# Bank-by-bank row maxima, and the first layer's modulation on TensorE in four column groups

## What was changed

Each bank of the maxima is now reduced by an instruction of its own, into `part_max`, as soon as its product is done, and a product of the next tile waits for its own bank alone; one small reduction at the head's end joins the 24 partial maxima. The maxima of GQA heads contract over 64 rows in place of 128 and wait for the high parts alone. The order of TensorE's work changes: the first maxima come one score step earlier, and the third block of values comes after the transposes. The 16 multiply-adds of a chunk leave VectorE: eight fp32 products with a 32-column weight, of which two columns are used, accumulate in four column groups of bank 7; ScalarE copies the bank out, and four products with a selection matrix add the groups up and transpose them.

```diff
@@ SyncE, order of a head's transfers
-                        sp.wait_ge(late_mac, (late_n(p, w) - 1) * MACS)
+                        sp.wait_ge(late_mac, (late_n(p, w) - 1) * DK)
...
+                    store_ctx(hh)
                     if not half:
                         load_ada(p, 1)
                     elif p + 1 < HEADS:
                         load_ada(p + 1, 0)
-                    store_ctx(hh)
@@ ScalarE
+                def mod_row(p, w):
+                    if has_late(l, p, w):
+                        act.wait_ge(late_mac, (late_n(p, w) + 1) * DK)
...
+                        nc.scalar.activation(ada_row[:, :], ps[:, TURN_BANK, :], ACT.Copy).then_inc(ada_row_done, 1)
...
                         ctx_out(y, opens)
-                        if not half:
-                            q_again(p)
                         if more:
                             highs(y + 1, p + half, half == 1, opens)
+                        mod_row(p - 1 + half, 1 - half)
                         if not opens:
                             out_pair(y - 1, l * HEADS + p - 1 + half, 1 - half)
                         exp_pair(y, half, 2, opens)
+                        if not half:
+                            q_again(p)
                         exp_pair(y, half, 3, opens)
@@ VectorE
-                def max_tile(y, t, first=False):
-                    dve.wait_ge(max_mm, y * MAX_TILES + t + 1)
-                    bank = MAX_BASES[t % 2 if first else 0]
-                    ins = nc.vector.tensor_reduce(neg_max[:, t:t + 1], ps[:, bank:bank + 3, 0:MAX_W], AX_XY, ALU.max,
-                                                  negate=True)
...
-                    ins.then_inc(max_done, 1)
+                def max_tile(y, t):
+                    for j in range(MAX_PIECES):
+                        dve.wait_ge(max_mm, y * (MAX_TILES * MAX_PIECES) + MAX_PIECES * t + j + 1)
...
+                        nc.vector.tensor_reduce(part_max[:, t, j:j + 1], ps[:, MAX_BANK + j, 0:MAX_W], AX_X, ALU.max)\
+                            .then_inc(max_done, 1)
+                def max_join(y):
+                    dve.wait_ge(max_done, y * MAX_STEPS + MAX_STEPS - 1)
+                    nc.vector.tensor_reduce(neg_max[:, 0:MAX_TILES], part_max[:, :, :], AX_X, ALU.max, negate=True)\
+                        .then_inc(max_done, 1)
...
-                def ada_sums(p, w, k0, k1):
...
                         ada_add(p - 1 + half, 1 - half)
-                        ada_sums(p, half, 0, 2)
                         for t in range(MAX_TILES):
                             if more:
                                 max_tile(y + 1, t)
-                            if t == 1:
-                                add_pair(y, half, 2, opens)
-                            if t == 2:
-                                add_pair(y, half, 3)
-                            if t == 5:
-                                add_pair(y, half, 4)
-                        ada_sums(p, half, 2, DK)
+                            if t in ADD_AFTER:                  # {2: 2, 4: 3, 5: 4}
+                                add_pair(y, half, ADD_AFTER[t], opens and t == 2)
+                        if more:
+                            max_join(y + 1)
@@ TensorE
-                        pe.wait_ge(q_high if half == 0 else q_low, y + 1)
+                        pe.wait_ge(q_high, y + 1)
                         pe.wait_ge(k_high, y + 1)
...
-                    q, k = (mq_hi, mk_hi) if half == 0 else (ga, ka)
+                    q, k = (mq_hi, mk_hi) if half == 0 else (ga[0:64], ka[0:64])
...
+                    for j in range(MAX_PIECES):
+                        if after_ada is not None and t == 0 and MAX_BANK + j == TURN_BANK:
+                            pe.wait_ge(late_ev, after_ada)
+                        if t:
+                            pe.wait_ge(max_done, y * MAX_STEPS + MAX_PIECES * (t - 1) + j + 1)
+                        nc.tensor.matmul(ps[:, MAX_BANK + j, 0:MAX_W], q[:, qs],
+                                         k[:, CTX + MAX_W * j:CTX + MAX_W * (j + 1)], start=True, stop=True)\
+                            .then_inc(max_mm, 1)
...
-                def ada_turn(p, w):
-                    pe.wait_ge(late_mac, (late_n(p, w) + 1) * MACS)
-                    turn(ada_acc[:, w], MAX_BANK).then_inc(late_mm, 1)
+                def mod_products(p, w):
+                    pe.wait_ge(late_loaded[w], p * 64)
+                    pe.wait_ge(pre_tab, 7)
+                    for k in range(DK):
+                        g = k % 4
+                        nc.tensor.matmul(ps[MOD_W * g:MOD_W * (g + 1), TURN_BANK, :], silu_pad[:, k, :],
+                                         ada_buf[:, w, k, :], start=(k < 4), stop=(k >= 4)).then_inc(late_mac, 1)
+                def mod_turn(p, w):
+                    pe.wait_ge(ada_row_done, ADA_PRE - ADA_DVE + late_n(p, w) + 1)
+                    settle(pe)
+                    for j in range(4):
+                        c0 = MAX_W + 2 * j
+                        ins = nc.tensor.matmul(ps[:, TURN_BANK, c0:c0 + 2], ada_row[:, j * P:(j + 1) * P],
+                                               mod_sel[:, :], start=True, stop=True)
+                    ins.then_inc(late_mm, 1)
...
                         values_ctx(y, p, half, opens)
+                        if ada:
+                            mod_products(*before)
                         if not opens:
                             values(y - 1, 1 - half, 2)
+                        score(2)
                         if ada:
-                            ada_turn(*before)
-                        score(2)
+                            mod_turn(*before)
+                        most(0)
                         score(3)
-                        most(0)
+                        most(1)
                         if not opens:
                             pair_sums(y - 1, 1 - half)
-                        most(1)
+                        most(2)
                         score(4)
-                        most(2)
+                        most(3)
                         values(y, half, 0, opens)
-                        most(3)
                         score(5)
                         most(4)
                         score(6)
                         most(5)
                         score(7)
                         most(6)
+                        most(7)
                         score(8)
-                        most(7)
-                        values(y, half, 1)
                         if more:
                             max_rows(y + 1)
+                        values(y, half, 1)
                         score(9)
```

More of the change, by code:

```diff
@@ L12 @@
 AX_X = mybir.AxisListType.X
-AX_XY = mybir.AxisListType.XY
 P = 128
@@ L171 @@
 PAIR_BUFS = 6
-OUT_BANK, MAX_BANK, MAX_W = 4, 5, 384
-MAX_BASES = (MAX_BANK, 0)
+ADD_AFTER = {2: 2, 4: 3, 5: 4}
+OUT_BANK, MAX_BANK, MAX_W, MAX_PIECES = 4, 5, 384, 3
+TURN_BANK = 7
+MOD_W = 32
+MAX_STEPS = MAX_TILES * MAX_PIECES + 1
 CONSTS = 7
@@ L290, in build @@
         o_n = place("o_n", [P, 2, 512], F32, ring_at + (RING + 3) * 4096)
+        ada_row = place("ada_row", [P, 512], F32, ring_at + (RING + 4) * 4096)
+        silu_pad = place("silu_pad", [P, DK, MOD_W], F32, ring_at + (RING + 4) * 4096 + 2048)
+        mod_sel = place("mod_sel", [P, 2], F32, ring_at + (RING + 4) * 4096 + 3072)
         wk = keep("wk", [P, 4, GW])
@@ L346, in build @@
         qst_g, p_first, p_c = phase(0, ("qst_g", [P, T], F32), ("p_first", [P, 2 * 512], F32), ("p_c", [P, CTX], F32))
-        qst_m, mq_hi, mq_lo, mk_hi, mk_lo, mv, ga, gb, ka, kb, gv, kst_g, neg_max, p_rest, sum_n = phase(
+        qst_m, mq_hi, mq_lo, mk_hi, mk_lo, mv, ga, gb, ka, kb, gv, kst_g, neg_max, part_max, p_rest, sum_n = phase(
             EVB, ("qst_m", [P, T], F32), ("mq_hi", [P, T], F32R), ("mq_lo", [P, T], F32R),
@@ L351, in build @@
             ("gv", [P, KT, P], F32), ("kst_g", [P, KEYS], F32),
-            ("neg_max", [P, 16], F32), ("p_rest", [P, PAIR_BUFS - 1, 2 * 512], F32), ("sum_n", [P, 512], F32))
+            ("neg_max", [P, 16], F32), ("part_max", [P, MAX_TILES, MAX_PIECES], F32), ("p_rest", [P, PAIR_BUFS - 1, 2 * 512], F32), ("sum_n", [P, 512], F32))
         p_acc = place("p_acc", [P, 2, 2 * 512], F32, rs_at)
@@ L1292, in q_again @@
                     nc.scalar.activation(gb[0:64, :], qst_g[0:64, :], ACT.Copy).then_inc(gb_done, 1)
+                def mod_row(p, w):
+                    if has_late(l, p, w):
+                        act.wait_ge(late_mac, (late_n(p, w) + 1) * DK)
+                        if not isinstance(p, int) or 2 * (p - 1) + w > 0:
+                            act.wait_ge(late_mm, late_n(p, w))
+                        nc.scalar.activation(ada_row[:, :], ps[:, TURN_BANK, :], ACT.Copy).then_inc(ada_row_done, 1)
                 def pair(p, first=False, last=False):
@@ L1320, in _ @@
                 pair(0, first=True)
-                with act.Fori(1, 5) as p:
+                pair(1)
```

(62 more changed lines are left out.)

## What the kernel has to compute

```python
def trunk_layer(x, mod, ...):
    shift1, scale1, gate1, shift2, scale2, gate2 = jnp.split(mod, 6, axis=-1)
    h = rms_norm(x, g1) * (1 + scale1) + shift1
    mix, new_ctx = token_mixers(h, ...)   # 6 MLA heads, Fourier mixing, 6 GQA heads
    x = x + gate1 * mix
    h = rms_norm(x, g2) * (1 + scale2) + shift2
    return x + gate2 * ((silu(h @ w_gate) * (h @ w_up)) @ w_down), new_ctx

def block_attention(q, k, v, scale):      # softmax attention; latent queries read
    s = einsum('bqhgd,bkhd->bhgqk', q, k) * scale      # cached and latent keys
    p = softmax(s, axis=-1)
    return einsum('bhgqk,bkhe->bqhge', p, v)
```

## The kernel as it stood

| what | value |
|---|---|
| median time | 3624.31 us |
| the profiled execution: its time, its span | 3630.11 us, 3628.3 us |
| busy share: TensorE, VectorE, ScalarE, GpSimd | 92%, 54%, 21%, 22% |
| 480 to 800 us (first layer's attention): VectorE busy | 279.17 us |
| 480 to 800 us: TensorE busy, granted clock | 251.63 us, 0.91 |
| 2300 to 2363 us (second layer's): VectorE, TensorE busy | 40.91 us, 56.31 us |
| 412 to 810 us: L1718, multiply-adds of the modulation | 114 of 748 ns, 80.5 us |
| 412 to 810 us: TensorE L2196 waiting for VectorE L1693 | 50.4 us in 8 waits |

### Profiler output for the unedited kernel

How to read it: one execution, slowest core, us unless ns; L and a number is a source line. 1 busy time by engine, 2 the same in 40 slices (tenths; PEclk the granted TensorE clock), 3 DMA queues, 4 the chain that set the end, 5 groups by cost and what they waited for, 6 DMA issues and landing times. The chain is left out here.

```text
span 3628.3 us, 48130 instructions
## 1 busy us (share of the span) xinstructions
PE 3330.1 (92%) x17912; PEld 2929.0 (81%) x17912; DVE 1968.0 (54%) x3040; ACT 751.8 (21%) x1163; POOL 797.9 (22%) x430
## 2 busy tenths in 40 slices
PE   7898887787989999999998988898899999999998
PEld 5887544445979999999988976455488999999998
DVE  7436588887175555555555455666625343334433
ACT  4212333333120000000023223444313000000001
POOL 1311112112222323222212111111221323223220
PEclk9998899899999999999999988999999999999999
DMA  5434523313111222221123335221120111111111
GB/s 189 135 106 121 164 75 111 87 51 91 44 58 59 66 73 66 72 69 58 59 57 99 132 103 142 56 59 45 52 81 27 47 41 46 35 46 45 36 35 52
DMA packets 306212, 271.26 MB, mean 75 GB/s; under 512 B 65778, under 2 KB 268292, under 8 KB 306100
## 3 DMA queue, kind: packets, MB, share of 16 engines
q1 hardware_dynamic: 277248, 234.28, 22.1%
q10 hardware_dynamic: 28852, 35.49, 2.7%
HBM read 221.81 MB, written 48.02 MB: 74 GB/s over the span
## 5 line engine op out<-in xcount | busy, mean ns | idle before, releaser
L1870 PE MATMUL ps<-h_hi,w_hi 128*128 128x384 f32 (+1 forms) x3072 | 1065.2, 347 | 48.4 <-DVE h_lo L1456 30.8
L1871 PE MATMUL ps<-h_lo,w_hi 128*128 128x384 f32 (+1 forms) x3072 | 1043.0, 340 | 0.0
L1872 PE MATMUL ps<-h_hi,w_lo 128*128 128x384 f32 (+1 forms) x3072 | 1042.3, 339 | 0.0
L1870 PEld LDWEIGHTS ps<-h_hi,w_hi 128*128 128x128 f32 (+1 forms) x3072 | 581.9, 189 | 68.1 <-issue 30.3
L1871 PEld LDWEIGHTS ps<-h_lo,w_hi 128*128 128x128 f32 (+1 forms) x3072 | 582.0, 189 | 11.6 <-issue 1.2
L1872 PEld LDWEIGHTS ps<-h_hi,w_lo 128*128 128x128 f32 (+1 forms) x3072 | 581.3, 189 | 3.2
L1791 DVE SCALAR_TENSOR_TENSOR x<-ps,lmod,x 128x384 f32<-128x384 f32 (+2 forms) x768 | 369.4, 512 | 334.9 <-PE ps L1872 334.8
L1829 DVE TENSOR_TENSOR wk<-ps,wk 128x384 f32<-128x384 f32 x132 | 73.5, 557 | 670.5 <-PE ps L1872 666.3
L1346 ACT ACTIVATE wk<-ps 128x384 f32<-128x384 f32 x132 | 64.9, 493 | 1481.2 <-PE ps L1872 1462.4
L1668 DVE TENSOR_REDUCE neg_max<-ps 128x1 f32<-128x1152 f32 x192 | 259.7, 1355 | 202.5 <-PE ps L2200 202.5
L1870 PE MATMUL ps<-act_hi,w_hi 128*128 128x384 f32 x1056 | 358.8, 340 | 0.0
(11 more groups left out here) (278 smaller groups left out, 4200.1 us busy)
## 6 DMA issues: line engine op xcount, KB each, us to landing
w_stage<-in_w_ffn_gate SPq DMA_DIRECT2D x44, 512.0 KB, 3.8
w_stage<-in_w_ffn_up SPq DMA_DIRECT2D x44, 512.0 KB, 3.7
w_stage<-in_w_ffn_down SPq DMA_DIRECT2D x44, 512.0 KB, 3.3
f_buf<-in_w_ada SPq DMA_DIRECT2D x176, 128.0 KB, 2.1
ada_buf<-in_w_ada SPq DMA_DIRECT2D x36, 512.0 KB, 6.1
s_in<-ev_p ACTq DMA_DIRECT2D x66, 192.0 KB, 2.0
w_stage<-in_w_in SPq DMA_DIRECT2D x24, 512.0 KB, 3.8
ada_w<-in_w_ada SPq DMA_DIRECT2D x4, 2048.0 KB, 18.2
```

What stands on the lines that cost most here:

```text
L1870: nc.tensor.matmul(out, wh, xh, start=first, stop=False)
L1871: nc.tensor.matmul(out, wh, xl, start=False, stop=False)
L1872: return nc.tensor.matmul(out, wl, xh, start=False, stop=last)
```

## On the chip

Faster: a run takes 0.67% less time than it did.

The kernel takes 3601.62 us after the change (median of 4 runs, 3597.24 to 3607.13) beside 3624.82 us before (4 runs): a ratio of 0.9933, with a 95% interval of 0.9916 to 0.9949. It is faster by 23 us where 64 us were forecast.

A forecast was written before the change was run, and what follows sets the result against it. VectorE was taken to bound the first-layer heads that carry a chunk of modulation. Gains of 60 us (modulation) and 10 us (maxima), less 5 us (first maxima), from 3624.82 us gave 3560 us, range 3532 to 3588.

The forecast's parts named there:

- 60 us of gain by the modulation: First-layer heads with a chunk: moving modulation from VectorE to TensorE returns about 60 of the 77 to 86 us it costs.
- 10 us by the maxima: Maxima reduced bank by bank: 10 us of gain over 24 heads, since nearly all the shortening is handed back.
- 5 us of loss for the first maxima of both layers: First maxima of both layers: 5 us of loss, because they alternated banks already.
- as estimated from two column groups that overlap: Modulation products on TensorE: eight cost 3.7 us at the pace of two column groups, about 1.9 us if four overlap.
- a phase of maxima 2 to 3 us shorter in each head: Maxima of each head: overlapped hand-over shortens the phase 2 to 3 us, counting three additions of exponentials and the join.
- The rival named in the forecast: Column groups run one after another (50 us) and dearer tile reductions lengthen 24 heads (55 us): 3650 us; slower had 0.04.

## Review

### Why the forecast was wrong

The forecast was 3560 us (3532 to 3588): 60 us of gain by the modulation, 10 us by the maxima, 5 us of loss for the first maxima of both layers. The kernel took 3601.62 us. The first term was right, and the second had the wrong sign.

**The modulation was priced right.** The forecast was that the first layer's nine heads with a chunk would gain some 60 us when 16 multiply-adds leave VectorE and eight products in four column groups, with a small turn, go to TensorE. With this part alone the kernel took 3566.17 us beside 3630.13 us, 64 us less, and a chunk costs a head 2.75 us in place of 9.63 us. In the trace of the changed kernel the products take 1.92 us, as estimated from two column groups that overlap, and the turn 0.95 us:

```profile
538.64 1.92 PE L2228 MATMUL ps<-ada_buf,silu_pad 128*32 128x512 f32 x16
540.50 2.79 PE L2181 MATMUL ps<-p_rest,gv 128*64 128x512 f32 x12
...
544.72 0.95 PE L2237 MATMUL ps<-mod_sel,ada_row 128*128 128x2 f32 x8
```

The Trainium skill's page "TensorEngine Tiling (Array Packing)", section "Theoretical Speedup", gives up to 2x for products of at most 64 columns and up to 4x for products of at most 32. The rows agree with that step: an instruction takes 0.12 us in four groups of 32 columns (1.92 us for 16), and 0.23 us in two groups of 64 (2.79 us for 12, the values right behind them).

Part of this gain is clock, which the forecast held in its difference of heads without naming it. Before the change the granted clock fell in eight heads of the first layer, where TensorE waited for the chunk: in one of them the wait of 5.82 us ended at 637.94 us, and the granted clock was 0.50, the 1.2 GHz level, from 637 to 643 us. With the modulation alone it fell within no head of that layer.

**The step that failed is the price of the maxima.** The forecast gave them 10 us of gain in all: a phase of maxima 2 to 3 us shorter in each head, nearly all of it handed back, because the values moved behind the transposes of the maxima stand before the last score step. Measured, the maxima as placed cost 35 us (3601.62 us against 3566.17 us with the modulation alone; 39 us by the ratios to the kernel before, 0.9933 and 0.9826). And the reason given is not the reason: with the values alone put back in front of the transposes the kernel took 3603.44 us. What the forecast put at nothing is the other move, of score step 8 (the last but one of ten) behind the last of the eight tiles of maxima: it left TensorE without work while VectorE did an addition of exponentials and the tile before.

**The main cause is the order of TensorE's work at a head's end.** With score step 8 put back between the last two tiles of the maxima and the values put back in front of the transposes, and everything else as changed, the kernel took 3546.02 us, 55.6 us less than as changed (59 us by the ratios, 0.9933 and 0.9771). VectorE sets two dates there. The last tile must wait until the banks of the one before are reduced: in a GQA head it starts 2.53 us after that one, in either order. And the transposes must wait for the last tile's reductions and for the join (the small reduction of the partial maxima). The old order has one piece of TensorE's work for each of the two waits, a score step for the first and the values for the second. The change took the score step to cover the second wait and sent the values behind the transposes, so the first wait is bare. With only the score step put back the second is bare instead, 1.17 us ahead of the transposes in a GQA head, and the time is 3599.33 us, the same as changed.

**A bare wait costs twice.** TensorE waits 0.74 us (MLA) or 1.16 us (GQA) ahead of the last tile, and its weight loads 0.28 us more before the second and before the third product of it. Behind that its clock falls to the lower level for about 4 us, over score step 8 and the transposes; in the changed kernel's trace this happened in 18 of the 22 heads that make maxima. The two costs can be read by setting each head, from transfer to transfer, beside the same head with the old end, where the clock fell within none. The three MLA heads without a fall took 1.43 to 1.47 us longer (32.72 us against 31.26 us in one) and the one such GQA head 1.10 us (30.05 against 28.95): that is the wait. With a fall, MLA heads took 2.98 to 3.08 us longer (34.25 against 31.26; one, the last to make maxima in the second layer, 4.02 us) and GQA heads 1.98 to 2.47 us. So a fall adds about 1.5 us to an MLA head and about 1.2 us to a GQA head. Twelve waits of MLA heads and ten of GQA heads come to about 28 us, and the falls make up the rest, some 26 of the 54 us by which these heads differ. This split is worked out from the heads of two traces, not measured by a run of its own: with small unused products put into the waits the falls went from 18 to 7 heads, but those products cost 0.64 us in an MLA head and 0.10 us in a GQA head, and the time went down by 7.6 us only.

**The other terms.** The rival named in the forecast did not happen. It was that the column groups run one after the other and that each tile's dearer reduction lengthens every head by 2.3 us, 3650 us in all (its terms, 50 us and 55 us on top of 3560 us, make 3665 us). Three reductions in a row take 1.49 us, not the 1.65 us that three single ones of 0.55 us make, and with the old end of a head the maxima as changed gain 20 us (3546.02 against 3566.17 us), their changed order of first tiles and additions included. That is 0.9 us for each of 22 heads, where the forecast had 2 to 3 us. The 5 us of loss for the first maxima, for which the forecast gave no row, did not come: in the first layer they took 12.52 us from the first product to the transposes before (386.37 to 398.89) and 12.38 us after (386.33 to 398.71).

### What to carry to other kernels

Where two engines hand a short piece of work to and fro, list the dates that the slower partner sets and give each of them a piece of independent work; moving a piece from one date to another only moves the hole. Price a reordering by the waits that it uncovers, not by what it takes off or puts onto a chain, and look at the granted clock behind each new wait: here a bare wait that cost a head 1.1 to 1.5 us cost about as much again in clock. Where a change has two parts, time each alone, since here one gained 64 us and the other lost 35.

### What the runs showed of the hardware that was not expected

The clock fell behind waits of 0.24 to 1.2 us in pieces; in one GQA head TensorE was still busy 1.77 of the 3 us before the fall. It did not fall behind each: of two MLA heads of one trace with the same wait (0.75 and 0.74 us) one kept the granted clock at 1.00 and took 32.7 us, the other had a fall and took 34.25 us. And it could fall where the profile shows TensorE fully busy: with the added products, an MLA head of the second layer shows

```profile
2406.00:2408.00 2.00, 2.00 (x19) 2.00 (x17) 1.84 (x5) 0.14 (x1) 0.00 (x0) 0.98 0.00 0
2408.00:2410.00 2.00, 2.00 (x6) 1.48 (x6) 1.67 (x4) 0.00 (x0) 0.00 (x0) 0.50 0.00 0
```

The first of these stretches holds the last two tiles' products and the added ones, the second a score step at half the clock. All 7 falls with the added products, and all 6 with the values put back as well, lay in MLA heads, where the added products contract over 64 rows (they make the next GQA head's maxima); none lay in the 10 GQA heads, where they contract over 128. Whether the rows are the cause was not tried: the two kinds of heads differ in more than that.
